# Samples' attention values: from two column tiles of 64 to four column tiles of 32 on TensorE

**Trace summary.** How to read it: one execution, slowest core, us unless ns; L and a number is a source line. 1 busy time by engine, 2 the same in 40 slices (tenths; PEclk the granted TensorE clock), 3 DMA queues, 4 the chain that set the end, 5 groups by cost and what they waited for, 6 DMA issues and landing times.

```text
span 788.4 us, 14422 instructions
## 1 busy us (share of the span) xinstructions
PE 615.6 (78%) x5143; PEld 463.6 (59%) x5143; DVE 293.3 (37%) x1548; ACT 125.5 (16%) x381; POOL 199.4 (25%) x385
## 2 busy tenths in 40 slices
PE   3999997799999978899898999647666666655720
PEld 1788886688888666644434777445445454544610
DVE  2000797899767756610000121523331111111106
ACT  3122222233236222210010000210000000000001
POOL 0188993896000223200000000012112131221110
PEclk9999999799999999999999999859668686776675
DMA  9743899988977999579999797639999999999914
GB/s 312 198 160 111 287 339 384 349 281 311 379 270 239 332 356 330 178 272 402 400 409 378 247 395 298 262 135 380 397 402 393 397 396 389 402 392 396 371 57 164
DMA packets 95976, 247.36 MB, mean 314 GB/s; under 512 B 9818, under 2 KB 55554, under 8 KB 87586
## 3 DMA queue, kind: packets, MB, share of 16 engines
q1 hardware_dynamic: 83874, 220.28, 75.1%
q0 software_dynamic: 7152, 19.28, 7.2%
q10 hardware_dynamic: 4880, 6.87, 2.5%
HBM read 237.16 MB, written 13.30 MB: 318 GB/s over the span
## 4 chain that ended last, share of the span: by engine, by line
PE 41%; DMA 24%; DVE 16%; issue 8%; POOL 5%; SPq 4%; ACT 1%; POOLq 0%; DVEq 0%; ACTq 0%
PE zps L860 21%; DVE kall L1257 8%; PE nps L1147 6%; DMA gain<-v_rows 4%; DMA kall<-in_cache_k 4%; DMA ring_all<-in_w_ret_o 4%; DMA headT<-in_w_up 3%; PE nps L1024 3%; DMA zret<-in_w_up 3%; DMA ring_all<-in_w_down 3%; SPq L425 2%; PE mps L1171 2%; PE zps L1136 2%; PE zps L838 1%; DVE xs L1340 1%
## 5 line engine op out<-in xcount | busy, mean ns | idle before, releaser
L860 PE MATMUL zps<-hT,ring_all 128*128 128x264 f32 x1152 | 278.0, 396 | 1.6 <-DVE hT L1438 1.0
L860 PEld LDWEIGHTS zps<-hT,ring_all 128*128 128x128 f32 x1152 | 219.9, 195 | 44.5 <-issue 3.3
L1257 DVE CUSTOM_DVE_ANT_0 kall<-kall,qb 128x128 f32<-128x128 f32 x512 | 139.1, 338 | 84.5 <-DMA kall<-in_cache_k 81.7
L584 POOL DMA_INDIRECT y_rows<-zatt,sidx_i x32 | 32.0, 999 | 182.9 <-DVE zatt L1599 182.3
L579 POOL DMA_INDIRECT zatt<-h_rows,tidx_i x16 | 15.6, 972 | 205.1 <-DVEq L1526 197.5
L1024 PE MATMUL nps<-ring_all,zret 128*64 128x512 f32 x256 | 59.0, 600 | 5.4 <-DMA ring_all<-in_cache_v 4.2
L860 PE MATMUL zps<-headT,ring_all 128*128 128x264 f32 x256 | 58.5, 388 | 4.9 <-DMA ring_all<-in_w_ret_o 3.5
L1136 PE MATMUL zps<-cst,zatt 64*128 64x64 f32 x128 | 17.7, 304 | 52.9 <-issue 43.7
L860 PEld LDWEIGHTS zps<-headT,ring_all 128*128 128x128 f32 x256 | 48.2, 190 | 16.0 <-issue 6.0
L1136 PEld LDWEIGHTS zps<-cst,zatt 64*128 64x128 f32 x128 | 15.3, 200 | 57.0 <-issue 57.0
L1593 DVE TENSOR_TENSOR zatt<-zatt,nps 128x64 f32<-128x64 f32 x32 | 7.1, 220 | 108.8 <-ACT zatt L799 108.8
(11 more groups left out here) (322 smaller groups left out, 714.5 us busy)
## 6 DMA issues: line engine op xcount, KB each, us to landing
ring_all<-in_w_in SPq DMA_DIRECT2D x32, 1024.0 KB, 8.2
kall<-in_cache_k SPq DMA_DIRECT2D x64, 512.0 KB, 5.8
ring_all<-in_cache_v SPq DMA_DIRECT2D x64, 512.0 KB, 7.6
ring_all<-in_w_gate SPq DMA_DIRECT2D x12, 1024.0 KB, 19.1
ring_all<-in_w_up SPq DMA_DIRECT2D x12, 1024.0 KB, 23.8
ring_all<-in_w_down SPq DMA_DIRECT2D x12, 1024.0 KB, 23.2
kall<-in_w_gate SPq DMA_DIRECT2D x5, 1024.0 KB, 20.0
kall<-in_w_up SPq DMA_DIRECT2D x5, 1024.0 KB, 25.2
```

The costliest lines, as they stand in the source:

```text
L584: pool.indirect_dma_start(out=y_rows.rearrange("r (c d) -> (r c) d", c=TILES), out_offset=bass.IndirectOffsetOnAxis(ap=col, axis=0), in_=y ...
L860: mm = pe.matmul(zps[m % 2][:, 0:T], w[:, k, P * fb:P * (fb + 1)], rhs[:, k, :], start=(k == 0), stop=(k == KT - 1))
L1257: ins = v.tensor_tensor_reduce(kh, kh, qb[b % 2][:, P * h:P * (h + 1)], 1.0, 0.0, ALU.mult, ALU.add, scores[:, pg, AH * b + h:AH * b + h + 1])
```

**Starting point.**

| what | value |
|---|---|
| time of the kernel, median of 3 | 790.74 us |
| profiled execution, its own time | 790.39 us |
| span of the profiled execution | 788.4 us |
| TensorE matmul busy | 615.6 us (78%) |
| TensorE weight load busy | 463.6 us (59%) |
| VectorE / ScalarE / GpSimd busy | 293.3 / 125.5 / 199.4 us |
| DMA, mean over the span | 314 GB/s |
| value products (line 1024), 256 instructions | 59.0 us busy |
| their weight loads | 16.7 us busy |

**Computes.**

```python
def moba_attend(q, kb, vb, kmean, q_pos):
    ...
    kg = gather_blocks(kb, idx).astype(jnp.float32)
    vg = gather_blocks(vb, idx).astype(jnp.float32)
    ...
    s = jnp.einsum('bhqd,bhqnkd->bhqnk', qf, kg)
    s = jnp.where(mask, s, -jnp.inf)
    ...
    return jnp.einsum('bhqnk,bhqnkd->bhqd', p, vg).astype(q.dtype)
```

**Patch.** A page's own sample lies in one of two groups of four samples. Only that group's 32 columns of `pw` are loaded now, into each of four column tiles of the array; each tile multiplies them with one quarter of the page's columns, and the result goes to the left or right 256 columns of the bank by group. The accumulation starts and stops once for each group. The turn into head columns does each head's two groups of samples apart.

```diff
                     p = 2 * (j % 4) + k
-                    for c in range(2):
-                        mm = pe.matmul(nps[0][64 * c:64 * (c + 1), :], pw[:, 512 * p + 64 * b:512 * p + 64 * (b + 1)],
-                                       ring[n % RING][:, DM * k + 512 * c:DM * k + 512 * (c + 1)],
-                                       start=(j == 0 and k == 0), stop=(j == N_V - 1 and k == 1))
+                    g, own = b // 4, 512 * p + 64 * b + 32 * (b // 4)
+                    for c in range(4):
+                        mm = pe.matmul(nps[0][32 * c:32 * (c + 1), 256 * g:256 * (g + 1)], pw[:, own:own + 32],
+                                       ring[n % RING][:, DM * k + 256 * c:DM * k + 256 * (c + 1)],
+                                       start=(j % 16 == 0 and k == 0), stop=(j % 16 == 15 and k == 1),
+                                       tile_position=(0, 32 * c), skip_group_check=True)
...
             for h in range(AH):
-                c, hc = h // 4, h % 4
-                mm = pe.matmul(mps[:, NB * h:NB * (h + 1)], vo[:, P * hc:P * (hc + 1)], ident[:, 64 * c + h:64 * (c + 1):AH],
-                               start=True, stop=True)
+                c, hc = h // 2, h % 2
+                for g in range(2):
+                    mm = pe.matmul(mps[:, NB * h + 4 * g:NB * h + 4 * (g + 1)], vo[:, 256 * g + P * hc:256 * g + P * (hc + 1)],
+                                   ident[:, 32 * c + h:32 * (c + 1):AH], start=True, stop=True)
```

**Forecast.** The prediction took transfers to bound the kernel between 343 and 428 us, with TensorE the second limit. It summed +1.7 (turn) - 0.9 (earlier start) - 0.5 (shallower dips) = +0.3 us to 791.0 us, range 788.8 to 794.5.

**After the run.** The edit cost 0.73% of the run time.

The changed kernel takes 799.49 us, the median of 15 executions (791.67 to 805.93). The kernel before, run beside it on the same chip, takes 791.7 us, also the median of 15 (789.06 to 796.13). The ratio is 1.0073, with a 95% interval of 1.0051 to 1.0095: slower, by 7.8 us in the medians. The ratios here leave out executions over 1.5% above the fastest of their kernel, the medians do not, so the two differ a little.

What follows compares the result with a forecast made beforehand.

Steps and rivals of the forecast that it cites:

- A pair of pages: Value stage: a pair falls from eight instructions in 1.96 us to sixteen in 1.04 us at full clock.
- all value products: Value stage: 32 pairs of pages fall from about 60 us to about 33 us, nearly all off the path.
- The first buffer comes free: Start of the value stage: the first ring slot comes free 0.9 us earlier, and the transfers follow.
- The turn: Between the last two retention projections: 16 instructions in 1.68 us become 32 in about 3.4 us, 1.7 us more.
- that goes through to the end: From the turn on: TensorE paces, so a shift there reaches the end of the kernel.
- TensorE would idle about 1.6 us in each 2.6 us: Value stage: TensorE idles about 1.6 us in each 2.6 us of a pair, which widens the range upwards.
- The row it gave for the half clock: Expert stage: cited for the clock falling to one half after a few idle us; sixteen instructions then took 1.94 us.
- that way: Where the last retention weights land: clock at half, 3.8 us projection and turn run slow, ending at 795 us.
- the earlier start of the transfers: Start of the value stage: transfers follow the earlier free ring slot, taking 0.9 us off the path.
- shallower dips of their rate: Transfers of the value stage: shallower rate dips give up to another 0.8 us, an estimate; 0.5 us in the sum.

**Why the prediction was wrong.**

**The main cause.** The prediction was 791.0 us, at most 794.5; the median is 799.49 us. The change takes TensorE work out of the value stage (343 to 428 us), which waits for transfers, so TensorE idles between pairs of pages, and its clock falls from 2.4 to 1.2 GHz in parts of it (the mean granted clock is 0.70 to 0.94 of full speed in four stretches of that stage in the changed kernel, 1.00 before). Projections of the retention output that come next can then start at half clock; they lie on the path and hold the ring, the six buffers through which weights and value pages come. The number that shows it: the kernel before, with only half of the columns of its value products and nothing else changed, took 797.31 us against 791.19 us (ratio 1.009, interval 1.0057 to 1.0122), with a clock of 0.72 to 0.85 in the same stretches. The other way round, the changed kernel with products added that do nothing but keep TensorE busy went from 799.73 to 795.33 us. The second cause is the longer turn of the values into head columns: alone in the kernel before, it cost 3.0 us (ratio 1.0043, 1.0015 to 1.0071). With both undone at once (TensorE kept busy, and half of the turn left out), the four column tiles kept, the kernel took 791.37 us against 794.24 us.

**A rival that the times do not separate.** The change, and the kernel before with half the columns, also give ring buffers back sooner, and the added products hold that back again. The traces speak for the clock. In one trace of the changed kernel both pairs of projection blocks inside the stage took 7.36 us, as before, and from the first value product to the product with the last retention weights it needs 85.1 us; the two traces with the old value stage need 84.9 and 85.3 us. Where pairs of blocks ran slow, by 2.9 to 3.4 us in sum, it is 87.1 to 88.0 us: in the other trace of the changed kernel, in the one with half of the turn, and in the kernel before with half the columns. That is one trace each, so a part of the loss may still be the earlier release.

Short bursts with a wait behind each ran at half clock in part of this stage: a pair of pages took 1.93 us there and 1.07 us at full clock. The Trainium skill's page "TensorE: Matmul & The Clock Gate", in the section "HAM oscillation — how this bites in real kernels", describes a like pattern, bursts of products shorter than the wait for the data of the next, each burst starting at half clock. The trace of the changed kernel agrees in part: the pair of pages behind a wait of 3.46 us ran at half clock, but those behind 1.05 and 1.50 us, at 416.18 and 418.75 us, took 1.07 us each. The Trainium skill's same page, in "Why this matters for your kernels", warns of long idle gaps between bursts; here the clock of the changed kernel fell again at about 408 and 421 us, where no gap since 401 us had been longer than 1.8 us, and the measurement decides.

**What held.** A pair of pages takes about 1.1 us at full clock instead of 1.96 us, and all value products take 33.9 us where the clock stayed up (about 33 were predicted; 40.3 us in the changed kernel). The first buffer comes free 0.85 us sooner after the stage's start. The turn takes 1.8 us more by itself (1.7 were predicted), and that goes through to the end: from the attention output projection on, all eight traces, of these and the experiments' kernels, need 349.5 to 350.6 us.

**The step that failed.** The prediction saw that TensorE would idle about 1.6 us in each 2.6 us, and that the clock had fallen to half elsewhere, but it let this only widen the range and put no term for it into the sum. The row it gave for the half clock, 609.00 to 610.50 us, shows 0.88 and comes after the slow instructions at 600.38 us; the clock was 0.50 from 600 to 602 us, behind 3 us in which TensorE was busy for 0.67 us. It also looked for the price in one place, where the last retention weights land, and priced that way at 795 us. In both traces of the changed kernel the block there took 3.80 us, the full-clock time. The traces of all kernels show three places. The pairs of projection blocks inside the stage took 8.8 to 10.2 us instead of 7.36 in the slow cases; behind a pair of 9.12 us the ring ran short (the queue that issues transfers waited 5.7 us for it, 3.8 us in the kernel before) and the transfers fell to 300 and 350 GB/s for 3 us each, where the kernel before had 408 and 410. The block with the last weights took 5.3 to 6.4 us instead of 3.8 in some executions. And the clock can fall around the turn itself, so that the block behind it took 5.5 us in the kernel before with a turn of 32 instructions and 6.5 us in the changed kernel with the added products. Without a term for any of them the sum of 791.0 us lies 8.5 us below the median.

**The gain that did not come.** The prediction took 0.9 us off for the earlier start of the transfers and 0.5 us for shallower dips of their rate, an estimate that it had put at up to 0.8 us and for which it gave no row. From the first value product to the product with the last weights the kernel before needs 84.9 us and the changed one 87.1 and 85.1 us in two traces, and with the added products 85.9 and 86.1 us. So, counted from the start of the stage, the buffers were released earlier and the last weights did not land earlier, in any trace. What took back the 0.85 us where the clock stayed up is not shown.

**What stays open.** The median is 7.8 us up and the traces of the changed kernel show 4.0 and 2.0 us in the stage. Both were among the fastest executions (in the second the value stage also began 3.8 us earlier than in the trace of the kernel before); that the others lose more by the same means is inferred from the kernels with one cause each, and from the mean clocks (0.861 in the median against 0.887), not seen in a trace of it. The nearest is the trace of the kernel before with half the columns, an execution of 798.47 us near that kernel's median: it lost 5.3 us between the first value product and the attention output projection. Nor do the parts add up in every way: the turn costs 3.0 us in the kernel before and 3.4 us in the changed one, but between the two kernels with added products it is 7.0 us, each taken against the kernel before on its chip.

**What to carry to other kernels.**

In a stage that waits for transfers, TensorE time off the path is not a gain, and may be a loss: look at what stands behind the stage, and price it at half clock. Before work is taken out of such a stage, ask whether TensorE still has a steady load in it; if not, put a term for the clock into the sum, in every place where a projection follows a wait. Where a layout change doubles a small step on the path, count that step first, and time such changes over ten executions or more: of the 7.8 us here, one trace showed 4.0 us and another 2.0 us.

**What the runs showed of the hardware.**

- TensorE's clock fell within stretches in which it is recorded as busy without a gap. In the kernel before with a turn of 32 instructions of four columns, the 3 us stretches from 441 and 444 us have 3.00 us busy and a clock of 0.83 and 0.60. In both traces of the changed kernel 32 such instructions took the time of full clock, and so did the projection behind them (3.81 us).
- The turn takes about the same time for an instruction of four columns as for one of eight: 32 instructions in 3.47 us, 108 ns each, against 16 in 1.68 us, 105 ns each. Weight loads are recorded for 2.95 of the 3.00 us from 433 us on in the changed kernel.
- The same kernel differs by up to 12 us between executions on one core (787.13 to 799.45 us for the kernel before), and the start of the value stage alone moved from 339.5 to 350.3 us between the traces.
